# Norm ahead of the feed-forward layers: sample tile first, sums of a pair split a position later, first chunk's products wait one by one

**Profile.** One profiled execution on the slowest core, in us unless ns is written; L12 is line 12 of the kernel. 1 busy time (PEld: TensorE's weight loads), 2 busy tenths in 40 slices (PEclk: granted clock), 3 DMA queues, 4 the chain that ended last, 5 costly groups with the idle time before them and its releaser, 6 DMA issues.

```text
span 2822.3 us, 47762 instructions
## 1 busy us (share of the span) xinstructions
PE 2561.0 (91%) x17040; PEld 2289.4 (81%) x17040; DVE 1704.3 (60%) x2842; ACT 940.0 (33%) x1786; POOL 1495.3 (53%) x1100
## 2 busy tenths in 40 slices
PE   5889999999599999999997888888769999999998
PEld 5669999998488888888886777767568888888887
DVE  4343544435537777777774343565546777777776
ACT  4431122211522232223236332444542323322321
POOL 5003332233578888888865000100268888888783
PEclk8899999999799999999998899999889999999999
DMA  4221012110021111111121231101011111111111
GB/s 138 63 61 53 25 45 54 46 46 8 17 64 46 45 45 50 54 49 52 45 68 35 66 90 23 23 23 42 16 38 44 54 45 45 51 48 48 48 45 73
DMA packets 191819, 136.27 MB, mean 48 GB/s; under 512 B 19632, under 2 KB 175472, under 8 KB 191664
## 3 DMA queue, kind: packets, MB, share of 16 engines
q1 hardware_dynamic: 187536, 130.40, 15.8%
q10 hardware_dynamic: 4160, 4.19, 0.5%
HBM read 125.32 MB, written 11.27 MB: 48 GB/s over the span
## 4 chain that ended last, share of the span: by engine, by line
PE 37%; POOL 32%; issue 16%; ACT 5%; DVE 5%; PEld 2%; POOLq 1%; DMA 0%; SPq 0%; PEldq 0%; ACTq 0%; DVEq 0%
PE ps L2113 14%; POOL w_in_lo L1330 11%; PE ps L2151 7%; POOL y_pair_lo L1330 5%; POOL x_pair_sum L1330 4%; POOL w_out_raw L1330 3%; POOL w_in_sum L1330 3%; PE ps L2478 3%; POOL w_raw L1330 3%; PE ps L2580 2%; POOL y_pair_sum L1330 2%; PE ps L2321 1%; PE ps L2351 1%; PE ps L2332 1%; POOL w_lo L779 1%
## 5 line engine op out<-in xcount | busy, mean ns | idle before, releaser
L1499 DVE TENSOR_TENSOR x<-x,ps 128x512 f32<-128x512 f32 (+1 forms) x1126 | 724.4, 680 | 210.4 <-PE ps L2175 134.9
L779 POOL TENSOR_TENSOR w_lo<-w_raw,w_hi 128x1024 fp32r<-128x1024 f32 x62 | 148.1, 2396 | 795.7 <-ACT w_hi L775 795.7
L2580 PE MATMUL ps<-h_blocks_hi,w_in_hi 128*128 128x264 f32 x2464 | 520.7, 286 | 25.9 <-POOL h_blocks_lo L1316 24.2
L2580 PE MATMUL ps<-h_blocks_hi,w_in_lo 128*128 128x264 f32 x2464 | 520.3, 286 | 0.0
L2580 PE MATMUL ps<-h_blocks_lo,w_in_hi 128*128 128x264 f32 x2464 | 519.5, 285 | 0.0
L2580 PEld LDWEIGHTS ps<-h_blocks_hi,w_in_hi 128*128 128x128 f32 x2464 | 398.5, 189 | 48.1 <-POOL h_blocks_lo L1316 24.4
L2580 PEld LDWEIGHTS ps<-h_blocks_hi,w_in_lo 128*128 128x128 f32 x2464 | 397.1, 189 | 17.9
L2580 PEld LDWEIGHTS ps<-h_blocks_lo,w_in_hi 128*128 128x128 f32 x2464 | 397.1, 189 | 17.2
L1330 POOL TENSOR_TENSOR w_in_lo<-w_raw,w_in_hi 128x512 fp32r<-128x512 f32 x220 | 303.7, 1381 | 150.3 <-ACT w_in_hi L803 150.3
L2175 PE MATMUL ps<-y_pair_hi,x_pair_hi 128*128 128x512 f32 x560 | 228.9, 409 | 48.0 <-DVE x L1499 34.1
L2113 PE MATMUL ps<-hT_hi,w_hi 128*128 128x352 f32 x864 | 208.2, 342 | 20.2 <-POOL w_lo L779 19.6
(11 more groups left out here) (300 smaller groups left out, 4749.3 us busy)
## 6 DMA issues: line engine op xcount, KB each, us to landing
w_raw<-in_w_ffn_in_dram SPq DMA_DIRECT2D x176, 256.0 KB, 3.0
w_out_raw<-in_w_ffn_out_dram SPq DMA_DIRECT2D x88, 256.0 KB, 2.8
w_raw<-in_w_in_hgrn_dram SPq DMA_DIRECT2D x52, 256.0 KB, 4.7
w_raw<-in_w_out_dram SPq DMA_DIRECT2D x32, 256.0 KB, 3.9
w_raw<-in_w_in_swa_dram SPq DMA_DIRECT2D x24, 256.0 KB, 4.1
x<-in_x_prompt_dram SPq DMA_DIRECT2D x8, 512.0 KB, 9.7
w_raw<-in_w_mem_kv_dram SPq DMA_DIRECT2D x16, 256.0 KB, 5.1
cache<-in_cache_mem_k_dram SPq DMA_DIRECT2D x4, 1024.0 KB, 7.2
```

Of the source, the lines that this page charges most:

```text
L779: nc.gpsimd.tensor_tensor(slot(1, s), raw[:, z, :], slot(0, s).bitcast(F32), ALU.subtract).then_inc(w_lo, 1)
L1499: return V_.tensor_tensor(out, a, b, op)
L2580: ins = mmul(ps[:, b + g, 0:QT], w_in[a][r][:, P * k:P * k + P], hx[v][:, 4 * op + k, QT * g:QT * g + QT], start=q < IN_NEW and k == 0 and ...
```

**Old kernel.**

| what | value |
|---|---|
| time, median of 3 | 2829.27 us (2825.72 to 2832.22) |
| profiled execution, its time and its span | 2824.06 us, 2822.3 us |
| TensorE busy | 2561.0 us, 91% |
| GpSimd, VectorE, ScalarE busy | 1495.3, 1704.3, 940.0 us |
| mean granted TensorE clock | 0.956 |
| TensorE at L2580 idle, released by h_blocks_lo | 24.2 us |
| ScalarE copy of 128x1024 | 1.04 us |
| from the end of a tile's adds to its inverted root, where nothing is in the way | 722.87 to 724.42, 1.55 us |

**Reference program.**

```python
def rmsnorm(x, g):
    xf = x.astype(F32)
    y = xf * lax.rsqrt(jnp.mean(xf * xf, axis=-1, keepdims=True) + EPS) * g.astype(F32)
    return y.astype(x.dtype)
...
        x = x + jnp.concatenate([tok.astype(dt), mo.astype(dt)], axis=-1) @ w_out[i]
        gu = rmsnorm(x, norm_ffn[i]) @ w_ffn_in[i]
        g, u = jnp.split(gu, 2, axis=-1)
        x = x + (jax.nn.silu(g) * u) @ w_ffn_out[i]
```

**Patch.** The sample tile goes first instead of last, so the pairs are finished at positions 2, 4, 6 and 8. The high and low parts of a pair's t12, b and t4 are made one position later, in that order, behind the first part "a" of the next pair; the sum t4 gets a buffer of its own, in the place of a block of raw weights (which is loaded after it has been read), and a counter of its own for "a". Each product of chunk 0 waits for its own operand instead of the last of all.

```diff
--- before.py
+++ after.py
@@ -180,7 +180,14 @@
 
 QT = T // 4
 QP = QT - TS // 4
-ORDER = [0, 4, 1, 5, 2, 6, 3, 7, 8]
+ORDER = [8, 0, 4, 1, 5, 2, 6, 3, 7]
+
+
+def norm_part(pos):
+
+    return ((pos + 1) // 2, (pos - 1) // 2 if pos else 4, pos > 0 and pos % 2 == 0)
+
+
 
 NPR = NCH // 2 - 1
 
@@ -277,6 +284,7 @@
         xn_ffn = rat("ffn_normed", 0, 2 * D)[:, :].rearrange("p (a d) -> p a d", a=2)
         gained_ffn = [rat(f"ffn_normed_gained{z}", 8192 + 4096 * z, D) for z in range(2)]
         hsum = rat("h_block_sums", 20640, 1024)
+        hlast = rat("h_block_last_sum", 61504, 512)
         w_sum = rat("w_in_sum", 17760, 512)
         W_OFF = [67648, 43072, 51264]
         w_in = [[rat(f"w_in_{v}{s}", off + 2048 * z, 512, F32R) for s, off in enumerate(W_OFF)]
@@ -365,8 +373,9 @@
         nV, nX = Steps(sem("norm_rstd_vec"), ["rstd"]), Steps(sem("norm_rows"), ["xn"])
         nG = Steps(sem("norm_gain_vec"), ["g0", "g1"])
         nT, nP = Steps(sem("norm_pe"), ["tr"]), Steps(sem("norm_pool"), ["lo"])
-        fH, fP = (Steps(sem("ffn_norm_hi_act"), ["a", "t4", "b", "t12"]), Steps(sem("ffn_norm_lo_pool"), ["a", "t4", "b", "t12"]))
-        fS = Steps(sem("ffn_norm_sums_vec"), ["t1", "t2", "t4", "t3"])
+        fHa, fPa = Steps(sem("ffn_norm_hi_act"), ["a"]), Steps(sem("ffn_norm_lo_pool"), ["a"])
+        fH, fP = (Steps(sem("ffn_sums_hi_act"), ["t12", "b", "t4"]), Steps(sem("ffn_sums_lo_pool"), ["t12", "b", "t4"]))
+        fS = Steps(sem("ffn_norm_sums_vec"), ["t1", "t2", "t3", "t4"])
         in_loaded, out_loaded = [sem(f"w_in_loaded{b}") for b in range(4)], [sem(f"w_out_loaded{b}") for b in range(4)]
         wA = Steps(sem("w_in_hi_act"), [f"h{q}" for q in range(7)])
         wP = Steps(sem("w_in_pool"), ["l0", "s3", "s2", "s1", "l1", "l2", "l3", "l4", "s6", "l5", "l6"])
@@ -502,12 +511,13 @@
 
             if i < 4:
                 return gained_ffn[half][:, P * first:P * (first + n)].rearrange("p (k t) -> p k t", k=n)
-            g = gained_ffn[0][:, 0:KT * TS].rearrange("p (k t) -> p k t", k=KT)
+            g = gained_ffn[1][:, 0:KT * TS].rearrange("p (k t) -> p k t", k=KT)
             return g[:, first:first + n, 16 * half:16 * half + 16].rearrange("p k (q c) -> p k q c", q=2)
 
         def h_sum(i, first, n):
             m = P if i < 4 else 16
-            t = hsum[:, first * m:(first + n) * m].rearrange("p (k t) -> p k t", k=n)
+            t = hlast[:, 0:4 * m] if first == KT else hsum[:, first * m:(first + n) * m]
+            t = t.rearrange("p (k t) -> p k t", k=n)
             return t if i < 4 else t.rearrange("p k (q c) -> p k q c", q=2)
 
         def pair_base(n, L):
@@ -736,12 +746,13 @@
                     in_next(3, t, 1)
 
                 j1 = MIX0[L] + MIX_JOBS[L]
-                for b in (0, 2, 3, 1):
+                for b in (0, 2, 3):
                     j = max(j for j in range(j1 - NRAW, j1) if raw_slot(j) == b // 2)
                     sp.wait_ge(w_hi, j + 1)
                     sp.wait_ge(w_lo, j + 1)
                     in_load(b, 0)
-                wait(sp, fP, 5 * L + 4, "t12")
+                wait(sp, fP, 5 * L + 4, "t4")
+                in_load(1, 0)
                 for b in range(4):
                     out_load(b, 0)
                 even(0)
@@ -986,27 +997,30 @@
 
                 r0, first = NORM_FFN[L], FOUT0[L] - 1
 
-                def hi(f, i, name, op, n, src):
-                    A(h_cols(0, op, n, i), src, ACT.Copy, fH, f, name)
-
-                for pos in range(NT + 2):
+                def hi(steps, f, i, name, op, n, src):
+                    A(h_cols(0, op, n, i), src, ACT.Copy, steps, f, name)
+
+                for pos in range(NT + 3):
                     if pos < NT:
-                        i = ORDER[pos]
                         act.wait_ge(x_added, first * OUTG + 2 * pos + 2)
-                        norm_in(r0 + pos, x[:, i, :], rows(i), xn_ffn)
-                    if pos >= 2:
-                        f, i, z = 5 * L + (pos - 2) // 2, (pos - 2) // 2, pos % 2
-                        if z == 0:
+                        norm_in(r0 + pos, x[:, ORDER[pos], :], rows(ORDER[pos]), xn_ffn)
+                    if 2 <= pos < NT + 2:
+                        z, i, half = norm_part(pos - 2)
+                        if not half:
                             wait(act, nG, r0 + pos - 2, "g1")
-                            hi(f, i, "a", O_B11, 2, h_part(i, 0, KT, 0))
-                        if z == 1 or i == 4:
-                            wait(act, fS, f, "t4")
-                            hi(f, i, "t4", O_T4, 1, h_part(i, 4, 4, 0))
-                            wait(act, fS, f, "t3")
-                            hi(f, i, "b", O_T3, 2, h_part(i, 0, KT, 1))
-                            hi(f, i, "t12", O_T1, 2, h_sum(i, 0, KT))
+                            hi(fHa, 5 * L + z, i, "a", O_B11, 2, h_part(i, 0, KT, 0))
                     if pos < NT:
                         norm_rows(r0 + pos, x[:, ORDER[pos], :], rows(ORDER[pos]), xn_ffn)
+                    if pos >= 3:
+                        z, i, half = norm_part(pos - 3)
+                        if half or i == 4:
+                            f = 5 * L + z
+                            wait(act, fS, f, "t2")
+                            hi(fH, f, i, "t12", O_T1, 2, h_sum(i, 0, KT))
+                            wait(act, fS, f, "t3")
+                            hi(fH, f, i, "b", O_T3, 2, h_part(i, 0, KT, 1))
+                            wait(act, fS, f, "t4")
+                            hi(fH, f, i, "t4", O_T4, 1, h_sum(i, KT, 4))
 
             def ffn(L):
                 C0, N0 = NCH * L, NPR * L
@@ -1311,17 +1325,21 @@
 
             def ffn_norms(L):
 
-                def lo(f, i, name, op, n, src):
-                    wait(pool, fH, f, name)
+                def lo(hi, out, f, i, name, op, n, src):
+                    wait(pool, hi, f, name)
                     nc.gpsimd.tensor_tensor(h_cols(1, op, n, i), src, h_cols(0, op, n, i).bitcast(F32),
-                                            ALU.subtract).then_inc(fP.sem, 1)
-
-                for i in range(5):
-                    f = 5 * L + i
-                    lo(f, i, "a", O_B11, 2, h_part(i, 0, KT, 0))
-                    lo(f, i, "t4", O_T4, 1, h_part(i, 4, 4, 0))
-                    lo(f, i, "b", O_T3, 2, h_part(i, 0, KT, 1))
-                    lo(f, i, "t12", O_T1, 2, h_sum(i, 0, KT))
+                                            ALU.subtract).then_inc(out.sem, 1)
+
+                for pos in range(2, NT + 3):
+                    z, i, half = norm_part(pos - 2)
+                    if pos < NT + 2 and not half:
+                        lo(fHa, fPa, 5 * L + z, i, "a", O_B11, 2, h_part(i, 0, KT, 0))
+                    z, i, half = norm_part(max(pos - 3, 0))
+                    if pos >= 3 and (half or i == 4):
+                        f = 5 * L + z
+                        lo(fH, fP, f, i, "t12", O_T1, 2, h_sum(i, 0, KT))
+                        lo(fH, fP, f, i, "b", O_T3, 2, h_part(i, 0, KT, 1))
+                        lo(fH, fP, f, i, "t4", O_T4, 1, h_sum(i, KT, 4))
 
             def ffn(L):
                 C0, N0 = NCH * L, NPR * L
@@ -1805,9 +1823,9 @@
 
                 r0, gain = NORM_FFN[L], S_FFN + KT * L
 
-                def free(f, name):
+                def free(steps, f, name):
                     if f % 5:
-                        wait(dve, fP, f - 1, name)
+                        wait(dve, steps, f - 1, name)
 
                 def sums(f, i, r):
 
@@ -1815,34 +1833,42 @@
                         return h_part(i, first, 4, half)
 
                     wait(dve, nG, r, "g1")
-                    free(f, "t12")
+                    free(fP, f, "t12")
                     tt(h_sum(i, 0, 4), part(0, 1), part(0, 0), ALU.subtract).then_inc(fS.sem, 1)
                     wait(dve, fS, f, "t1")
                     tt(h_sum(i, 4, 4), part(4, 1), h_sum(i, 0, 4), ALU.subtract).then_inc(fS.sem, 1)
                     wait(dve, fS, f, "t2")
-                    wait(dve, fP, f, "a")
-                    tt(part(4, 0), part(4, 0), h_sum(i, 4, 4), ALU.subtract).then_inc(fS.sem, 1)
                     tt(part(0, 1), part(4, 1), part(0, 1), ALU.subtract).then_inc(fS.sem, 1)
-
+                    free(fP, f, "t4")
+                    tt(h_sum(i, KT, 4), part(4, 0), h_sum(i, 4, 4), ALU.subtract).then_inc(fS.sem, 1)
+
+                dve.wait_ge(w_lo, MIX0[L] + MIX_JOBS[L])
                 for pos in range(NT + 2):
                     if pos < NT:
                         for n in range(2):
                             add_group(o * OUTG + 2 * pos + n, ORDER[pos], n, scaled)
                     if pos >= 2:
-                        r, m, half, f = r0 + pos - 2, rows(ORDER[pos - 2]), pos % 2, 5 * L + (pos - 2) // 2
+                        r, m = r0 + pos - 2, rows(ORDER[pos - 2])
+                        f, i, half = norm_part(pos - 2)
+                        f += 5 * L
```

(19 more changed lines are left out.)

**Predicted.** It took a longer VectorE, ScalarE and GpSimd ring, then product 1's low weights behind it, to bound the start of feed-forward: 8.8 us plus 1.6 us clock, +10.4 us a layer, +21 for two, some 2 back; 2849 us, range 2833 to 2861.

**After the run.** New time over old: 1.0073, so slower.

| what | before | after |
|---|---|---|
| time, median of 4 runs of either | 2827.87 us (2825.72 to 2832.22) | 2849.12 us (2847.9 to 2850.37) |
| ratio to before | | 1.0073, 95% interval 1.0056 to 1.0091 |
| profiled execution, its time and its span | 2824.06 us, 2822.3 us | 2848.39 us, 2846.6 us |
| mean granted TensorE clock | 0.956 | 0.951 |

The change made the kernel 21 us slower, 0.73%. No engine does more work: the page after shows the same busy times within 0.3%, so what grew is waiting.

A forecast was written before the change was run, and what follows sets the result against it.

The forecast's parts named there:

- 0.82 given to slower: Whole kernel: chance given to a slower time; faster got 0.08 and within 0.2% got 0.10.
- VectorE would wait, before it gains a pair's second tile: Loop ahead of feed-forward: the tile's one buffer is read by GpSimd's low part, now one position later behind two others.
- The ring: Two positions ahead of feed-forward: add to root, copy, three low parts, gain, sums, adds; about 15.4 us instead of 11.06.
- that of the sums: Sums within the two-position loop: 744.59 - 741.52 = 3.07 us of the about 15.4 us.
- product 0 would start near 773 us: Chunk 0, first layer: product 0 starts on its own operand, 2.3 us earlier.
- the last pair's second tile would be gained near 778.5 us: End of the loop, first layer: sums then end near 782, GpSimd's three low parts near 787.3 us.
- the weights of product 1 stand behind these low parts: GpSimd's program order: weights start near 787.3 instead of 775.17; product 1 near 788.6 instead of 779.82, 8.8 us later.
- product 1 begins again at the lower clock: TensorE, chunk 0: a product there takes 4.55 us against 2.9 at full clock, 1.6 us more.
- some 2 us would come back in later waits on GpSimd: After chunk 0: some 2 us of the +21 us for two layers may be regained.
- The sum: Both feed-forward layers: +10.4 us a layer, +21 for two, of which some 2 us may come back.
- The strongest way to the other side: Feed-forward layers: old ring of 11 us holds, products overlap the last low parts; about 5 us saved each, 2819 us.
- What the change was to take away: Loop ahead of feed-forward: the wait for a pair's sums leaves ScalarE's path; no separate size given.

**Why the prediction was right.**

The time was forecast at 2849 us and came out at 2849.12 us, slower by 0.73% with 0.82 given to slower. The main cause of the measured outcome is that the change makes the low parts of a pair's sums one position later, which puts three GpSimd operations of about 2.35 us each into a ring with VectorE and ScalarE (each step waits for the one before it, and the first for the last of the round before): two positions of the loop ahead of the feed-forward layer take 15.03 us instead of 11.06 us. With this lag alone undone, and the rest of the change kept, the kernel took 2823.02 us, 2.6 us below its before (10.77 us for two positions).

Point by point:

- That VectorE would wait, before it gains a pair's second tile, for the low part that reads the one buffer: right. It idled 6.53 us there, released by GpSimd. The ring was forecast at 15.4 us and measured 15.03 us. The term that was too long is that of the sums: 3.07 us in the forecast, 2.66 us measured (751.73 to 754.39 us), since the first of them took 0.69 us and not the 1.09 us of the row that was read. From the end of the adds to the end of the copy it was 2.45 us, where 2.5 were forecast.
- That product 0 would start near 773 us, 2.3 us earlier: it started at 774.45 us, 0.8 us earlier, 1.5 us later than forecast. I had followed the engines only from the adds of position 7 on, put near 754 us, and these ended at 755.8 us. Part of that is a wait that I had not counted: the gain of the first pair's second tile waited 2.84 us for the sample tile's low part "b", which ended at 735.28 us (the view puts the wait down to the transposes, but these had ended at 731.42 us). In the kernel where the second tile has a place of its own this gain started right behind the adds, without a wait.
- That the last pair's second tile would be gained near 778.5 us and its low parts be done near 787.3 us: the gain ended at 780.4 and the low parts at 789.0 us. The path was right, 1.5 to 1.9 us later throughout.
- That the weights of product 1 stand behind these low parts and start it near 788.6 us instead of 779.82 us: it started at 790.33 us, released by w_in_lo. When these weights were made ahead of the last pair's sum parts, product 1 came 3.0 us sooner behind product 0, where 4.8 were expected, and the kernel took 2843.64 us.
- That product 1 begins again at the lower clock and loses 1.6 us: right in kind, too small in size. After 10.93 us without work its 24 matmuls took 795.64 - 790.33 = 5.31 us, where one at full clock takes 2.94 us, so 2.4 us. The timeline of TensorE shows it: pairs of matmuls start 0.44 us apart up to 795.3 us (granted clock 0.50, 1.2 GHz), then 0.245 us apart (granted clock 1.00, 2.4 GHz). Product 0 before the change ran at the lower level only up to about 778.7 us, the first 3.4 us of its 4.55 us. The Trainium skill says in "TensorE: Matmul & The Clock Gate", Part 1, that the array is slower after it stood; the trace agrees, by these two paces.
- That some 2 us would come back in later waits on GpSimd: wrong, nothing did. The wait before the first pair product is 4.02 us in both kernels. GpSimd feeds that stretch too and was itself late: it began the weights of product 1 at 788.91 instead of 775.17 us.
- The sum: 10.4 us a layer, 21 us less some 2 in all, on 2829.27 us. The profiled executions lie 12.9 and 11.4 us apart in the two layers, 24.3 us in all, so every term that missed was too small there: product 1 came 1.7 us later than forecast, its clock cost 0.8 us more, and nothing came back. The medians lie 21.25 us apart, and 23.5 us if the 13 later runs of before (2825.64 us) are taken. The median of before was itself 1.4 us lower with a fourth run than the one that I added to. So the mechanism was right, and the hit within 1 us is partly luck.
- The strongest way to the other side, the old ring with overlapped products, 5 us saved a layer and 2819 us: with the parts made at the pair's own position again the ring was the old one, the products did overlap with the low parts, and the kernel took 2823.02 us, 2.6 us less than its before. Counted from the section's first add, product 0 started 8.1 us and product 1 3.0 us earlier than before the change. But product 1 then ran at the lower clock (5.38 us instead of 2.94 us), so 0.5 us was left in the first layer and 2.1 us in the second.

What the prediction did not see is that the buffer is only one of two ways in which GpSimd holds VectorE. With the second tile written to a place of its own, so that no buffer is waited for, two positions still took 14.44 us and the kernel 2843.26 us: the first sum of VectorE then ran beside a low part on GpSimd and took 2.73 us instead of 0.69 us. With that low part cut to an eighth as well (the output is then not the reference's), it took 0.83 us, two positions 12.55 us and the kernel 2832.54 us, 2.4 us above its before (in its profiled execution the two stretches ahead of the output pairs are still 6.1 us longer than before the change). So the low parts of the pair before are in the way wherever they fall into the time of the sums or of the gain ahead of them; at the pair's own position, as before, most of them fall elsewhere. Not all: the 1.09 us of the first sum in the kernel before are this contention already, since the sum starts at 741.52 us beside a GpSimd low part (739.69 to 742.07 us) and ends 0.54 us behind it.

What the change was to take away, ScalarE's 2.69 us wait for a pair's sums, is in fact gone after it; that wait is no part of the new ring. And the waits of the products one by one seem worth a little: with a single wait for all seven the kernel took 2852.77 us, 3.7 us more than the changed kernel, though the intervals of the two ratios overlap.

Open stays how much of the loss belongs to each of the three low parts, and what the sample tile first is worth by itself; no run had it alone.

**What to carry to other kernels.**

Before a step is moved a position later to free one engine, list the buffers that it reads and who writes them next: the reader's delay becomes the writer's wait, with everything in the reader's queue ahead of it. A wait split into several gives no more than the work whose operands are ready early (here one product of seven); look what else the second product waits for, and what that stands behind (here the low parts of its weights, in GpSimd's program order). And where a wait between two engines is taken away so that they run side by side, check that the operations themselves keep their length.

**What the runs showed of the hardware.**

A VectorE subtraction with two SBUF inputs (128x512, float32) takes 0.69 us while GpSimd idles. Beside GpSimd subtractions it took 2.73 us (it began 0.17 us after a GpSimd operation of 2.36 us), 2.65 us (0.24 us after one of 2.34 us), 1.58 and 1.63 us (beside ones of 1.26 and 1.71 us), and 0.83 us (beside one of 0.47 us). In each of these cases it ended 0.54 to 0.55 us after the GpSimd operation did. GpSimd's 128x512 operation went from 1.25 to 1.71 us when it came second. VectorE's gains and adds, which read one tile from PSUM, kept their 1.28 us and 1.40 to 1.49 us beside the same GpSimd operations. The Trainium skill says in "SBUF — State Buffer", section "Who interferes with whom", that the two engines share a pair of ports as an exclusive lock and that a VectorE instruction with two SBUF inputs contends with a GpSimd instruction that reads SBUF; these rows agree, and add that the VectorE operation stands for about the rest of the GpSimd one.
